# Splitting the last block behind five post-norms and moving the second mixer's softmax weights one unit earlier

## What was changed

Four edits. (1) Behind the five post-norms the last block is evacuated in two halves of two chunks; the sum of the first three blocks is folded ahead of that evacuation; ScalarE squares the two halves, and TensorE adds the folded sum and the four squared chunks in five matmuls with the ones (`post_stat`), in a bank of its own for all but `mix_post`. (2) In `prep_x` behind `final` and three post-norms, the first four chunks of X are updated one by one, each signalled to ScalarE, in place of four together. (3) In the second mixer `n_weights` stands at unit start + 2 on VectorE, where it stood at start + 3. (4) The sum of `attn` is folded one unit later and summed two units later, its TensorE queue does not wait for the root, and the first block of `wo_a` is evacuated at unit 6; `rec` is folded ahead of the first unit of `wo_r`.

```diff
@@ tensor @@
+            def post_stat(name):
+                pe.wait_ge(colsum_ready, N[name] + 1)
+                pe.wait_ge(acc_free, PH[UNDER[name]]["c0"] + 3)
+                pe.matmul(acc[:, post_bank(name), 0:T], ones[:, :], colsum, start=True, stop=False)
+                for h in range(2):
+                    pe.wait_ge(post_sq, 2 * POSTS[name] + h + 1)
+                    for k in range(2):
+                        at = 512 * h + T * k
+                        mm = pe.matmul(acc[:, post_bank(name), 0:T], ones[:, :], S[:, at:at + T],
+                                       start=False, stop=h == 1 and k == 1)
+                mm.then_inc(stat_ready, 1)
                 pe.wait_ge(var_ready, N[name] + 1)
...
-            stat("final", colsum)
+            post_stat("final")
...
-                if n == 1:
-                    stat("attn", colsum)
+                if n == 3:
+                    stat("attn", colsum, wait=False)
...
                 if n == 1:
-                    stat("rec", colsum)
-            stat("mix_post", colsum)
+                    pe.wait_ge(var_ready, N["attn"] + 1)
+                    stat("rec", colsum, wait=False)
+            pe.wait_ge(var_ready, N["rec"] + 1)
+            post_stat("mix_post")
@@ scalar @@
+            def take_halves(ph, name):
+                g = ph["c0"] + 3
+                b = bank_of(g)
+                act.wait_ge(units_used, ph["u0"] + 4 * ph["upc"])
+                act.wait_ge(acc_free, g)
+                act.activation(T1[:, 0:2, :], acc[:, b:b + 2, T:2 * T], ACT.Copy).then_inc(half_t1, 1)
+                act.activation(T1[:, 2:4, :], acc[:, b + 2:b + 4, T:2 * T], ACT.Copy).then_inc(t1_full, 1)
+
+            def post_squares(name):
+                src, done, count = last_quarter(name)
+                act.wait_ge(colsum_ready, N[name] + 1)
+                for h in range(2):
+                    if h == 0:
+                        act.wait_ge(half_y, POSTS[name] + 1)
+                    else:
+                        act.wait_ge(done, count)
+                    act.activation(S[:, 512 * h:512 * (h + 1)], src[:, 2 * h:2 * h + 2, :].rearrange("p c t -> p (c t)"),
+                                   ACT.Square).then_inc(post_sq, 1)
@@ vector @@
+            def early_fold(name):
+                dve.wait_ge(ssq_done, POOLED[name] + 1)
+                chain(dve.tensor_tensor(S[:, 2048:2560], S[:, 0:512], S[:, 512:1024], ALU.add))
+                dve.tensor_tensor(S[:, 1024:1280], S[:, 2048:2304], S[:, 2304:2560], ALU.add)\
+                   .then_inc(colsum_ready, 1)
...
+                        if post and c == 3:
+                            early_fold(post)
+                            evac(ph, c, i, halves=post)
...
-                    if update and c % 4 == 0:
+                    if update and c == 0:
+                        update(0, 0)
+                    if update and c < 3:
+                        update(0, c + 1)
+                    elif update and c % 4 == 0:
                         update(c // 4)
...
-                def update(g):
+                def update(g, one=None):
+                    if one is not None:
+                        t, x = T2[:, one, :], X[:, one, :]
+                        chain(dve.scalar_tensor_tensor(t, y[:, first + one, :], v(gain, one), RSTD[:, :],
+                                                       ALU.mult, ALU.mult))
+                        dve.tensor_tensor(x, x, t, ALU.add).then_inc(done if one == 3 else first_x, 1)
+                        return
...
-                if s - 3 in NSTART:
-                    n_weights(NSTART.index(s - 3))
+                if s - 2 in NSTART:
+                    n_weights(NSTART.index(s - 2))
...
-                if n % 4 == 3:
-                    c = n // 4
-                    dve.wait_ge(units_used, ph["u0"] + n + 1)
+                if n in (6, 7, 11, 15):
+                    c = (6, 7, 11, 15).index(n)
+                    dve.wait_ge(units_used, ph["u0"] + 4 * c + 4)
...
-                if n == 0:
+                if n == 1:
                     dve.wait_ge(n_of, 8)
                     fold("attn", HFc[:, OF + 4:OF + 8, :])
-                if n == 1:
+                if n == 4:
                     rstd("attn")
...
+            fold("rec", HFc[:, OF + 12:OF + 16, :])
...
-                if n == 0:
-                    fold("rec", HFc[:, OF + 12:OF + 16, :])
```

More of the change, by code:

```diff
@@ L257, in program @@
         ones_set = sem("ones_set")
+        half_c = sem("half_c")
+        half_t1, half_y, post_sq, first_x = sem("half_t1"), sem("half_y"), sem("post_sq"), sem("first_x")
         rt_ps, rt_sb, rt_out, bias_loaded = sem("rt_ps"), sem("rt_sb"), sem("rt_out"), sem("bias_loaded")
@@ L313, in block_of, with last_quarter, post_bank @@
             return dict(u0=ph["u0"] + c * ph["upc"], upc=ph["upc"])
+        def last_quarter(name):
+            Y = OPF[:, 4096:8192].rearrange("p (c t) -> p c t", t=T)
+            return {"final": (X[:, 12:16, :], ssq_src, SRC["final"] + 4),
+                    "ff1_post": (Y[:, 12:16, :], acc_free, PH["in_c"]["c0"]),
+                    "mix_post": (HFc[:, 12:16, :], wo_done, 4),
+                    "ff2_post": (Y[:, 12:16, :], acc_free, PH["ple_gate"]["c0"]),
+                    "ple_post": (HFc[:, 32:36, :], y_done, 4)}[name]
+        def post_bank(name):
+            return 7 if name == "mix_post" else (bank_of(PH[UNDER[name]]["c0"] + 3) + 4) % 8 + 3
         def v(name, c=0, n=1):
@@ L326, in program @@
                ("ff1", 16), ("mixp", 16), ("nsa", 16), ("ff2", 16), ("ple", 16), ("p", 1)]
+        FIRST_X = {n: i for i, n in enumerate(["ff1_pre", "mix_pre", "ff2_pre", "ple_pre"])}
+        POSTS = {n: i for i, n in enumerate(["final", "ff1_post", "mix_post", "ff2_post", "ple_post"])}
+        UNDER = {"final": "down", "ff1_post": "ff1_down", "mix_post": "wo_r", "ff2_post": "ff2_down", "ple_post": "ple_proj"}
+        HALF_T1 = {n: i + 1 for i, n in enumerate(["final", "ff1_post", "ff2_post", "ple_post"])}
         SRC = {n: 4 * i for i, n in enumerate(["ffn", "final", "ff1_pre", "mix_pre", "ff2_pre",
@@ L494, in _, with stat @@
         def _(pe):
-            def stat(name, src, bank=7):
+            def stat(name, src, bank=7, wait=True):
                 pe.wait_ge(colsum_ready, N[name] + 1)
@@ L499, in stat @@
                 pe.matmul(acc[:, bank, 0:T], ones[:, :], src, start=True, stop=True).then_inc(stat_ready, 1)
+                if wait:
+                    pe.wait_ge(var_ready, N[name] + 1)
+            colsum = S[:, 1024:1280]
+            def post_stat(name):
[9 more added lines that the diff above has]
+                mm.then_inc(stat_ready, 1)
                 pe.wait_ge(var_ready, N[name] + 1)
-            colsum = S[:, 1024:1280]
             def late_stat(norm, ph):
@@ L717, in _ @@
             gemm("down", *from_hidden(0))
-            stat("final", colsum)
+            post_stat("final")
             gemm("ff1_up", *from_op(XS["ff1"]), norm="ff1_pre")
             gemm("ff1_down", *from_hidden(1))
-            stat("ff1_post", colsum)
+            post_stat("ff1_post")
             gemm("in_c", *from_op(XS["mixp"]))
@@ L938, in _ @@
                 if n == 1:
-                    stat("rec", colsum)
-            stat("mix_post", colsum)
+                    pe.wait_ge(var_ready, N["attn"] + 1)
+                    stat("rec", colsum, wait=False)
+            pe.wait_ge(var_ready, N["rec"] + 1)
+            post_stat("mix_post")
             gemm("ff2_up", *from_op(XS["ff2"]), norm="ff2_pre")
             gemm("ff2_down", *from_hidden(2))
-            stat("ff2_post", colsum)
+            post_stat("ff2_post")
             gemm("ple_gate", *from_op(XS["ple"]), norm="ple_pre")
             gemm("ple_proj", lambda k: HR[:, 8 + k, :, :], lambda u: pe.wait_ge(xs_lo, XS["p"] + 1))
-            stat("ple_post", colsum)
+            post_stat("ple_post")
         @block.scalar
@@ L984, in take, with gemm @@
                 act.activation(T1[:, 0:tiles, :], acc[:, b:b + tiles, T:2 * T], ACT.Copy).then_inc(t1_full, 1)
-            def gemm(name, after=lambda c, i: None, tiles=4, norm=None):
+            def take_halves(ph, name):
[15 more added lines that the diff above has]
+                                   ACT.Square).then_inc(post_sq, 1)
+            def gemm(name, after=lambda c, i: None, tiles=4, norm=None, post=None):
                 ph = PH[name]
@@ L993, in block @@
                         splits(ph, c, i, 1 if norm and isinstance(i, int) and c == 1 else 0)
+                    if post and c == 3:
+                        take_halves(ph, post)
+                        post_squares(post)
+                        return
                     take(ph, c, i, tiles)
@@ L998, in block @@
                     after(c, i)
-                run_blocks(act, ph, block, peel=1 if norm else 0)
+                run_blocks(act, ph, block, peel=2 if post else 1 if norm else 0)
```

(126 more changed lines are left out.)

## What the kernel has to compute

```python
def rmsnorm(x, g):
    y = xf * lax.rsqrt(jnp.mean(xf * xf, axis=-1, keepdims=True) + RMS_EPS)
    return (y * g.astype(jnp.float32)).astype(x.dtype)
...
    x = x + conv_glu_ffn(rms_norm(x, g_ffn[l]), w_up[l], conv_w[l], conv_b[l], w_down[l])
    return rms_norm(x, g_final)                                             # final
...
        h = h + 0.5 * rmsnorm(swiglu(u, ff1...), ff1_post_g[i])             # ff1_post
        o = jnp.concatenate([rmsnorm(o_attn, attn_out_g[i]), rmsnorm(o_rec, rec_out_g[i])], axis=-1)
        h = h + rmsnorm(o @ w_out[i], mix_post_g[i])                        # mix_post
        u = rmsnorm(h, ff2_pre_g[i])
        h = h + 0.5 * rmsnorm(swiglu(u, ff2...), ff2_post_g[i])             # ff2_post
        gate = jax.nn.sigmoid(rmsnorm(h, ple_pre_g[i]) @ w_ple_gate[i])
        h = h + rmsnorm(gate * (p[i] @ w_ple_proj[i]), ple_post_g[i])       # ple_post
```

## Baseline

| | us |
|---|---|
| median of 3 runs (3467.72 to 3478.9) | 3475.13 |
| the profiled execution's own time | 3482.28 |
| its span | 3480.0 |
| TensorE busy in it | 3276.7 (94%) |
| VectorE busy in it | 2117.0 (61%) |
| ScalarE busy in it | 1576.1 (45%) |
| GpSimd busy in it | 89.3 (3%) |

### Profiler output for the unedited kernel

One profiled execution on the slowest core, in us unless ns is written; L12 is line 12 of the kernel. 1 busy time (PEld: TensorE's weight loads), 2 busy tenths in 40 slices (PEclk: granted clock), 3 DMA queues, 4 the chain that ended last, 5 costly groups with the idle time before them and its releaser, 6 DMA issues.

```text
span 3480.0 us, 51874 instructions
## 1 busy us (share of the span) xinstructions
PE 3276.7 (94%) x19838; PEld 2905.3 (83%) x19838; DVE 2117.0 (61%) x2268; ACT 1576.1 (45%) x1873; POOL 89.3 (3%) x38
## 2 busy tenths in 40 slices
PE   8999988999999998999999989987879999999976
PEld 7989976888888886888888878977878888888865
DVE  5666665666665547555555458544785555555466
ACT  5445444554554434444444335435544444443343
POOL 0000200000000100000000000000010000000001
PEclk9999998999999999999999999988999999999988
DMA  7545553666666664666666655733446666655533
GB/s 248 176 146 164 163 164 98 192 187 187 187 187 191 189 187 133 193 193 187 188 188 190 189 169 158 206 92 91 133 133 187 191 188 187 187 189 190 188 124 103
DMA packets 321856, 595.63 MB, mean 171 GB/s; under 512 B 18276, under 2 KB 41988, under 8 KB 321732
## 3 DMA queue, kind: packets, MB, share of 16 engines
q1 hardware_dynamic: 313856, 587.27, 55.0%
q10 hardware_dynamic: 7876, 6.63, 0.6%
HBM read 591.70 MB, written 2.13 MB: 171 GB/s over the span
## 4 chain that ended last, share of the span: by engine, by line
PE 89%; DVE 6%; ACT 3%; issue 1%; DMA 0%; POOL 0%; ACTq 0%; POOLq 0%; DVEq 0%
PE acc L538 25%; PE acc L540 24%; PE acc L543 23%; PE acc L576 4%; PE acc L578 4%; PE acc L579 4%; DVE wl L1389 1%; ACT wh L966 1%; DVE T L1508 1%; DVE X L1513 0%; ACT OPR L1017 0%; DVE SM L1879 0%; ACT HF L1234 0%; ACT S L1234 0%; DVE RSTD L1467 0%
## 5 line engine op out<-in xcount | busy, mean ns | idle before, releaser
L1389 DVE TENSOR_TENSOR wl<-raw,wh 128x1024 fp32r<-128x1024 f32 x1112 | 1385.4, 1254 | 1146.9 <-ACT wh L966 1145.4
L966 ACT ACTIVATE wh<-raw 128x1024 fp32r<-128x1024 f32 x1112 | 1165.6, 1057 | 1388.7 <-PE acc L543 1090.2
L540 PEld LDWEIGHTS acc<-OPR,wl 128*128 128x128 f32 x5056 | 960.0, 190 | 211.4
L538 PE MATMUL acc<-OPR,wh 128*128 128x512 f32 x2692 | 1065.0, 401 | 47.4 <-DVE OPR L1491 40.4
L540 PE MATMUL acc<-OPR,wl 128*128 128x256 f32 x5056 | 1030.3, 280 | 0.0
L543 PE MATMUL acc<-OPR,wh 128*128 128x512 f32 x2364 | 939.5, 397 | 0.0
L538 PEld LDWEIGHTS acc<-OPR,wh 128*128 128x128 f32 x2692 | 517.9, 192 | 72.2 <-issue 37.5
L540 PEld LDWEIGHTS acc<-HR,wl 128*128 128x128 f32 x2208 | 414.8, 188 | 94.9
L538 PE MATMUL acc<-HR,wh 128*128 128x512 f32 x1138 | 447.0, 396 | 3.4 <-DVE T L1403 2.3
L543 PEld LDWEIGHTS acc<-OPR,wh 128*128 128x128 f32 x2364 | 445.8, 189 | 0.0
L540 PE MATMUL acc<-HR,wl 128*128 128x256 f32 x2208 | 439.7, 278 | 0.0
(11 more groups left out here) (304 smaller groups left out, 1903.3 us busy)
## 6 DMA issues: line engine op xcount, KB each, us to landing
raw<-in_w_up SPq DMA_DIRECT2D x176, 512.0 KB, 4.4
raw<-in_ff_w_gate SPq DMA_DIRECT2D x176, 512.0 KB, 3.7
raw<-in_ff_w_up SPq DMA_DIRECT2D x176, 512.0 KB, 4.3
raw<-in_ff_w_down SPq DMA_DIRECT2D x176, 512.0 KB, 3.7
raw<-in_w_in SPq DMA_DIRECT2D x170, 512.0 KB, 4.0
raw<-in_w_down SPq DMA_DIRECT2D x88, 512.0 KB, 3.7
raw<-in_w_out SPq DMA_DIRECT2D x64, 512.0 KB, 3.7
raw<-in_w_ple_gate SPq DMA_DIRECT2D x32, 512.0 KB, 3.7
```

The costliest lines, as they stand in the source:

```text
L538: pe.matmul(acc[:, b + t, :], wh[:, s, col:col + P], x, start=first, stop=False)
L540: mm = pe.matmul(acc[:, b + t, 0:T], wl[:, s, col:col + P], x[:, 0, :], start=False, stop=last and t % 2 == 0)
L966: act.activation(wh[:, s, :], raw[:, s, :], ACT.Copy).then_inc(hi_done, 1)
L1389: dve.tensor_tensor(wl[:, s, :], raw[:, s, :], wh[:, s, :].bitcast(F32), ALU.subtract)\
```

## Timing with the edit

Run time went down by 1.1%.

| | before | after |
|---|---|---|
| median | 3473.45 us (4 runs) | 3435.57 us (4 runs, 3435.18 to 3437.18) |
| ratio | | 0.9892, 95% interval 0.9875 to 0.9909 |
| span of the profiled execution | 3480.0 us | 3434.9 us |
| TensorE busy in it | 3276.7 us | 3275.5 us |
| mean granted clock | 0.967 | 0.977 |

The kernel is 37.9 us faster (the median of before has one run more here than ahead of the prediction). The two profiled spans differ by 45.1 us, more than the medians do: the profiled execution of before was one of its longer ones. TensorE's busy time is the same to 1.2 us, but only because two changes in it cancel: the sums behind the norms grew from 9.7 us to 24.7 us, and all its other work became some 16 us shorter at a higher granted clock.

The account below looks back on a forecast made before the run. The prediction took TensorE to bound the kernel, with gains where its idle time goes: 18 + 12 (heads) + 7 (inner norms) + 2 (post-norms) = 39 us, so 3436 us, 8 times in 10 between 3414 and 3456.

Parts of the forecast that it names:

- The heads: Second mixer's seven heads, whose transposes wait for VectorE's weights: moved one unit earlier, 18 us of waits plus 12 us of clock.
- The waits: Second mixer's heads: weights one unit earlier stand ahead of a split, 2.6 us less wait per head, 18 us over seven.
- The clock: Second mixer's heads: with waits of under 2 us the clock should mostly stay up, 12 us more.
- the 1.7 us forecast: Second mixer's heads: extra cost per head of work at half clock behind the wait; 2.5 us at the one examined.
- The two inner norms: attn summed two units later and rec folded earlier remove two waits of some 3 us: 7 us with what follows.
- The post-norms: Behind the post-norms: halves, early fold, ScalarE's squares and single updates together bring only about 2 us.
- the halves, the early fold and ScalarE's squares: Post-norms: cut some 2.5 us of VectorE work, but five sums run at half clock; 0.8 us gained at each of four.
- the single updates of X: Behind the norms: next matmuls start 0.6 us sooner, but three norms cost 0.7 us of VectorE time.
- half-clock sums would eat into the gain: Post-norms: five sums at half clock stand where one stood, against some 2.5 us cut from VectorE's work.
- nothing at the last: Last post-norm: no gain from halves and early fold, since its early fold waits for GpSimd.
- The way to slower that was named: VectorE awaits exponentials, delaying splits 3 us at eight heads; sums cost 1 us per post-norm: about 3504 us; slower, chance 0.03.

## Review

### Why the total came out right, and which terms did not

The time was forecast at 3436 us, and 3435.57 us was measured. The main cause of the outcome is the one named first: VectorE's softmax weights for the second mixer's heads. Moved one unit earlier on VectorE, with nothing else changed, they took the kernel from 3473.64 to 3448.97 us, 24.7 of the 38 us.

**The heads, 30 us forecast, 24.7 measured.** Seven heads' transposes on TensorE waited for VectorE's weights. The forecast had two parts. The waits: 2.6 us less at each of seven, 18 us; the trace has 29.9 us before and 12.1 us after, 17.8 us. That step was right. The clock: 12 us, on the ground that waits of under 2 us would leave it up. That step was too high. The heads' stretch lost 6.7 us beyond its waits. The price of one such wait was, if anything, set too low: with five of the waits left in place and filled with matmuls whose result nobody reads, the kernel became 10.3 us faster, 2.1 us per filled wait against the 1.7 us forecast. What failed is the step that the waits left over would be under 2 us and leave the clock up. That was true of their mean (1.7 us) and not of each: the wait that the forecast looked at was of 4.82 us, and 2.6 less is 2.2. The six that remained are of 1.12 us twice, 2.15, 2.21 twice and 3.33 us. Behind the two short ones the granted clock stayed at 1.00; behind the other four it fell, to 0.53 over the 2.5 us behind one of 2.21 us. There it came back up sooner (after 3.4 us where it had been 6.8), and by the mean clocks of the whole heads' stretch (0.95 after, 0.89 before) some 13 of its 134 us passed at half clock where 35 of 158 had; that is the part that was won.

**The two inner norms, 7 us forecast, 10.3 measured.** Added to the heads, their edit took 3448.97 to 3438.65 us. In the trace 7.9 us of it lie between the last head and the end of the output projection. The two waits for these norms' sums went as forecast (3.2 us each before, 0.3 and 1.3 us in the changed kernel), and with them three short ones of 3.3 us together. What the forecast left out is the price: with `attn` later, the first block of its projection is evacuated at the seventh unit where it was at the fourth, and TensorE now waits 4.02 us for that PSUM space and then works at half clock for 6.8 us. So a part of what the inner norms could give is still there to be had; how much, no run here shows. The remaining 2.4 us of the gain are within what runs differ by.

**The post-norms, 2 us forecast, 3.1 measured, but from the other half of the edit.** The forecast gave the halves, the early fold and ScalarE's squares 0.8 us at each of four norms, and the single updates of X nothing on balance. The runs show the opposite. With the single updates taken back and the halves kept, the kernel took 3439.66 us; with neither it took 3438.65 us, so the halves brought nothing on balance. With both it takes 3435.57 us, so the single updates are worth about 4 us by the medians, and 2.7 us by the traces at the four norms that have them.

Why the halves give so little shows behind `final`. VectorE before, from the last evacuation on:

```profile
1317.62 1.22 DVE L1403 TENSOR_TENSOR T<-acc,T 128x1024 f32<-128x1024 f32 x1
...
1323.49 0.43 DVE L1460 TENSOR_TENSOR S<-S 128x256 f32<-128x256 f32 x1
1325.74 1.75 DVE L1467 RECIPROCAL RSTD<-S 128x256 f32<-128x256 f32 x1 [1.82 <-ACT S L1005]
```

and after:

```profile
1314.49 0.68 DVE L1481 TENSOR_TENSOR S<-S 128x512 f32<-128x512 f32 x1
...
1317.60 0.69 DVE L1530 TENSOR_TENSOR X<-X,T 128x512 f32<-128x512 f32 x1
1322.07 1.75 DVE L1570 RECIPROCAL RSTD<-S 128x256 f32<-128x256 f32 x1 [3.78 <-ACT S L1065]
```

VectorE's part shrank from 6.30 us (1317.62 to 1323.92) to 3.80 us (1314.49 to 1318.29), 2.5 us as forecast; then it waits 3.78 us where it waited 1.82. TensorE and the clock in that wait, and behind `mix_post`, where no weight split stands ahead of the early fold and TensorE has not been idle:

```profile
1315.69 1.22 PE L528 MATMUL acc<-S,ones 128*128 128x256 f32 x2 [3.53 <-DVE S L1482]
1317.74 3.78 PE L533 MATMUL acc<-S,ones 128*128 128x256 f32 x8 [0.83 <-ACT S L1039]
...
2513.09 0.67 PE L528 MATMUL acc<-S,ones 128*128 128x256 f32 x2 [0.71 <-issue]
2515.09 2.40 PE L533 MATMUL acc<-S,ones 128*128 128x256 f32 x8 [1.33 <-ACT S L1039]
```

```profile
1318.00:1321.60 3.60, 3.53 (x8) 2.27 (x8) 0.29 (x1) 1.95 (x3) 0.00 (x0) 0.51 0.00 1
...
2514.00:2517.60 3.60, 2.26 (x8) 1.35 (x8) 2.74 (x4) 1.33 (x3) 0.00 (x0) 1.00 0.45 144
```

The four sums take 3.78 us at half clock and 2.40 us at full clock, pauses included. From the last weight matmul to the reciprocal the change brought 0.5 us at `final` (10.38 to 9.90), between -0.2 and +0.1 us at `ff1_post` and `ff2_post` (9.01 to 9.18 and 8.87), 3.4 us at `mix_post` (9.05 to 5.65), and cost 1.5 us at `ple_post` (14.20 to 15.74). The 3.4 us are themselves not safe: in two other kernels with the same code at `mix_post` the clock fell during the four sums and the time was 6.6 and 6.9 us. That half-clock sums would eat into the gain was in the forecast; 0.8 us at each of four was the wrong size, and "nothing at the last" was wrong too, as it was a loss: its early fold stands ahead of the evacuation and waits there 6.62 us for GpSimd. With that norm taken back whole the reciprocal began at 14.19 us again.

Why the single updates give more: the forecast charged three norms 0.7 us of VectorE's time for the smaller operations and let the next matmuls start 0.6 us sooner. The smaller operations cost 0.18 us behind `ff1_post`, since most of them run while VectorE would have waited for ScalarE's rounded copy. And VectorE is not what ends those stretches throughout; TensorE starts 0.8 to 1.0 us earlier behind the reciprocal, and from one norm to the next the time became 0.3, 1.3, 0.4 and 0.7 us shorter, the clock's part included. Behind `ff1_post` TensorE's three waits for its operand are 10.1 us with single updates and 11.0 us with the updates together.

The total was near the measurement by luck: a term that was 5.3 us too high (the heads, through the clock) met two that were 3.3 and 1.1 us too low (the inner norms, and the post-norms through the single updates). The way to slower that was named, VectorE standing for ScalarE's exponentials and holding back the splits, did not appear: VectorE has no idle time ahead of the weights at any of the eight heads; in one it goes from an operation that began at 2318.78 us (0.42 us long) to the weights at 2319.11 us.

### What to carry to other kernels

Where engines work through queues in order, look at what stands ahead of the operation that the bounding engine waits for; one index moved a small operation ahead of a 1.2 us split and a 1.2 us evacuation and gave 25 us over seven heads. Price such a wait by its length and by the work done at half clock behind it, and don't book the second part as saved until the wait that is left is seen to leave the clock up. Work moved from VectorE to the end of an idle stretch of TensorE ran at half clock here; start it before TensorE has idled, and don't put a wait for a third engine ahead of an evacuation. When an operation is moved later to free one wait, ask who waits for what it releases: the later evacuation cost a new wait of 4 us.

### What the runs showed of the hardware that was not expected

- **Idle waits of 2.2 us were enough for the clock to fall, and waits of 1.1 us were not.** Behind a wait of 2.21 us the granted clock was 0.53 for 2.5 us and 0.82 for the next 3; behind the two heads' waits of 1.12 us it stayed at 1.00. Where it falls it is on the lower of the two levels, 1.2 of 2.4 GHz. The Trainium skill, page "TensorE: Matmul & The Clock Gate", section "HAM oscillation — how this bites in real kernels", describes a kernel whose matmuls start slow again after every wait; the trace of before agrees, with a stretch at 0.50 behind a head's wait of 4.8 us.
- **Matmuls whose result nobody reads held the clock up.** 14 of them, 3.29 us, in each of five waits raised the mean clock of the heads' stretch from 0.89 to 0.99 and made the kernel 10.3 us faster. The same 14 held it behind `ff1_post` (sums of 1.99 us) and not behind `final` (3.61 us), where a pause of 1.35 us followed. The length of that pause doesn't settle it alone: in a head a pause of 1.69 us behind the same 14 left the clock at 1.00.
- **GpSimd and VectorE slow each other.** GpSimd's square of the third block of ple_post took 2.75 us before, while VectorE multiplied two operands from SBUF, and 1.89 us after, while VectorE stood still. Before:

```profile
3452.62 2.75 POOL L2093 TENSOR_TENSOR S<-HF 128x1024 f32<-128x1024 f32 x1
```

  After:

```profile
3406.02 1.89 POOL L2225 TENSOR_TENSOR S<-HF 128x1024 f32<-128x1024 f32 x1
```

  The Trainium skill, page "SBUF — State Buffer", section "Who interferes with whom", says that a VectorE instruction with two inputs in SBUF contends with a GpSimd instruction that reads SBUF; the trace agrees: VectorE's own square beside it took 2.80 us before, where its square behind `final` took 1.22 us in the same trace.
